# Paged attention in 37 even rounds, with key pages loaded over all partitions

## The chip, the core and the metric

The kernel runs on one core of one Trainium2 chip. The metric is the device time of one execution in microseconds (us).

TensorE multiplies, VectorE, ScalarE and GpSimd work on elements, and the sync queue (SP) issues the transfers; the engines run apart from each other and meet at semaphores. `eng.wait_ge(s, v)` holds an engine's queue until semaphore `s` has reached `v`; `.then_inc(s, 1)` raises it when the instruction is done. Each queue works strictly in the order in which the program lists its instructions, so a wait holds everything behind it.

## The reference

One inference step of a two-layer decoder trunk, for a prompt of 512 tokens and 8 sample sequences of 4 new tokens. The change touches layer 0's mixer: an input projection gives the gates of a short convolution, and q, k and v of an attention with 8 heads of 64. The prompt attends to itself; each sample attends to 2,048 past keys, which lie in 16 pages of 128 rows, found by a page table.

```python
def fox_attend(q, k, v, cq, ck, q_pos, k_pos):
    s = jnp.einsum('bqhd,bkhd->bhqk', q, k, preferred_element_type=jnp.float32) * (HEAD_DIM ** -0.5)
    s = s + (jnp.transpose(cq, (0, 2, 1))[:, :, :, None] - jnp.transpose(ck, (0, 2, 1))[:, :, None, :])
    s = jnp.where(k_pos[None, :] <= q_pos[:, None], s, -jnp.inf)
    p = jax.nn.softmax(s, axis=-1)
    return jnp.einsum('bhqk,bkhd->bqhd', p.astype(v.dtype), v)

# fox_sample: the past keys and values, page by page
k_all = jnp.concatenate([k_pool[page_table].reshape(bsz, p_len, h, d).astype(k_new.dtype), k_new], axis=1)
v_all = jnp.concatenate([v_pool[page_table].reshape(bsz, p_len, h, d).astype(v_new.dtype), v_new], axis=1)

# ab_inputs: gates of the short convolution
yc, new_hist = causal_dwconv(gc * hv, hist, conv_w)
y_a = gb * yc
```

Behind it come the output projection, a ConvFFN, a Conformer module and a second ConvFFN.

## The kernel before

Activations stay in SBUF with the channels on the partitions and 544 token columns (512 prompt, 32 sample). Dense projections run slab by slab: SP loads a slab of weights, ScalarE rounds it to a high part, GpSimd forms the low part (L622, L635), and TensorE makes three products per tile (high x high, high x low, low x high) into a pair of PSUM banks (L1577). All of the attention lies between the q, k, v slabs and the output projection. There four kinds of work are woven into one list of 150 steps (`NSTEP = NPAGE + VLAG`, 128 + 22), which each engine's program walks in its own order:

- **Key pages, in groups of four** (32 groups; batch b has groups 4b to 4b + 3). SP loads page i of a group onto partitions 32i to 32i + 31, four rows of 2 KB on each (L450). VectorE transposes the whole group in 32x32 blocks by one instruction of 2,048 columns (`keys_turned`, L1204). TensorE multiplies by `q_blk` with 128 small matmuls (`score_group`, L1683), ScalarE copies the raw scores (`scored`, L810), TensorE turns them back (`keys_back`, L1691), and VectorE adds the key bias (`logits`, L1215). There are four buffers of a group; SP loads group n + 4 when the scores of group n are done.
- **Softmax per batch.** `new_scores` and `new_logits` (with the reduce L1226) add the new keys, `max_turn`, `biggest`, `max_spread` and `shift` (L1238) subtract the maximum, ScalarE takes the exponents (L837), `total` (L1244) and `exp_sums` (L1723) add them, `inverse` inverts.
- **Value pages.** TensorE multiplies two pages every second step, 22 steps behind their keys (`value_page`, L1738, with the new values at L1734), `values` scales (L1261), `own_heads` (L1746) and `placed` put the result in its place. There are six buffers of a page.
- **Prompt blocks**, 32 of them (8 heads x 4 row blocks of 128 to 512 columns), one every second step in steps 0 to 63: `block_score` (L1766), `bias` on VectorE (L1185 to L1191), `block_exp` on ScalarE (L824), `block_inverse` (L1197), `block_scaled` on GpSimd (L642), `block_turn` (L1776), `block_turned`, `block_value` (L1787), and per head `c_spread` (L1754), `spread` (L830) and `head_cum`; per pair of heads `attended` copies the result out of PSUM (L1169).
- **Gate slabs**, 12 in 48 quarters of 12 matmuls of 272 columns (`gate_quarter`, L1815), from step 68 on: 36 quarters up to step 127 and 12 behind it. When a slab's last quarter is done, VectorE scales the result (`gate_out`, L1031). For the second of each three slabs it also forms the convolution's input, with the copy L1298 and six multiply-adds (L1311 to L1315); behind the third, ScalarE and VectorE split the result into high and low (`gate_low`, L1323).

A score group waits for its transposed keys and for the logits of the group before it. Each engine's program is written out; the order in it decides what a late piece of work holds up.

## Time and profile before

| | us |
|---|---|
| median of 3 runs | 1747.86 (1734.99 to 1752.03) |
| the profiled execution, its own time | 1736.88 |
| its span, first to last instruction | 1735.2 |
| TensorE matmul busy in the span | 1560.2 (90%) |
| TensorE weight loads | 1421.3 (82%) |
| VectorE, ScalarE, GpSimd busy | 829.0 (48%), 526.6 (30%), 599.8 (35%) |
| score matmuls L1683, busy | 70.5 |
| key transposes L1204 | 73.4 (32 of 2.3) |

Busy time overlaps between engines; only the chain, or the idle time of the engine that paces a stage, says what time is worth. The granted clock of TensorE is given as a share of full speed: 1.00 is 2.4 GHz, 0.50 is 1.2 GHz, and means in between are mixtures of the two. "issue" is time in which an engine waited for nothing that the profile shows.

### The profile page before, as it was taken

The numbers are of one execution on the slowest core, as the hardware profiler recorded it, in microseconds if no ns is written. First come the engines' busy times: TensorE is split into PE (matmuls) and PEld (weight loads), VectorE is DVE, ScalarE is ACT, GpSimd is POOL, SyncE is SP. The second block draws the span as 40 slices with busy tenths as digits, with TensorE's granted clock in tenths as the row PEclk, the third lists the DMA queues.
The fourth block names the chain that finished last, engine by engine and source line by source line (L and its number), as shares of the span: only waits on it lengthen the run. The fifth ranks groups of instructions, "written<-read, shape, count | busy, mean of one in ns | idle before, by whom it ended". The sixth has DMA issues, their size and how long they took to land.

```text
span 1735.2 us, 38515 instructions
## 1 busy us (share of the span) xinstructions
PE 1560.2 (90%) x15516; PEld 1421.3 (82%) x15516; DVE 829.0 (48%) x1382; ACT 526.6 (30%) x853; POOL 599.8 (35%) x322
## 2 busy tenths in 40 slices
PE   4996889878787999999999998888589999999998
PEld 4994455466666999999999997778379999999998
DVE  5537554535543354420344229999744544024421
ACT  3463222211111332222222354424254333122221
POOL 3312121201112345544545325223023555445442
PEclk9996676798888999999999999889799999999999
DMA  5415576688845323223232322111022332332222
GB/s 155 112 53 152 129 173 162 157 222 230 221 153 176 86 73 97 78 80 109 80 91 61 102 83 61 37 36 48 1 61 65 92 97 65 93 107 75 79 72 76
DMA packets 239075, 177.84 MB, mean 102 GB/s; under 512 B 9944, under 2 KB 202920, under 8 KB 238872
## 3 DMA queue, kind: packets, MB, share of 16 engines
q1 hardware_dynamic: 238812, 175.61, 36.6%
q8 instruction: 90, 1.47, 0.4%
q0 software_dynamic: 144, 0.52, 0.1%
q14 instruction: 29, 0.24, 0.0%
HBM read 170.93 MB, written 6.02 MB: 102 GB/s over the span
## 4 chain that ended last, share of the span: by engine, by line
PE 74%; DVE 13%; issue 7%; ACT 3%; SPq 1%; DMA 1%; DVEq 1%; POOL 0%; ACTq 0%; POOLq 0%
PE banks L1577 55%; PE banks L1815 4%; PE banks L1683 4%; DVE prod L1505 2%; PE banks L1766 2%; PE banks L1738 2%; PE banks L1787 2%; DVE tmp L1524 1%; DVE sg L1524 1%; PE banks L1691 1%; PE banks L1776 1%; PE banks L1754 1%; DVE sb L1185 1%; PE banks L1971 1%; DVE yc L1510 1%
## 5 line engine op out<-in xcount | busy, mean ns | idle before, releaser
L622 POOL TENSOR_TENSOR w_l<-w_raw,w_h 128x1024 fp32r<-128x1024 f32 (+2 forms) x196 | 448.0, 2287 | 425.6 <-ACT w_h L733 405.9
L1577 PE MATMUL banks<-xa_h,w_h 128*128 128x272 f32 x1856 | 392.9, 293 | 31.9 <-DVE ua L1031 24.2
L1577 PE MATMUL banks<-xa_h,w_l 128*128 128x272 f32 x1856 | 388.9, 291 | 0.0
L1577 PE MATMUL banks<-xa_l,w_h 128*128 128x272 f32 x1856 | 387.3, 291 | 0.0
L1577 PEld LDWEIGHTS banks<-xa_h,w_h 128*128 128x128 f32 x1856 | 298.0, 192 | 36.0 <-DVE ua L1031 26.7
L1577 PEld LDWEIGHTS banks<-xa_l,w_h 128*128 128x128 f32 x1856 | 296.6, 192 | 0.0
L1577 PEld LDWEIGHTS banks<-xa_h,w_l 128*128 128x128 f32 x1856 | 294.5, 192 | 0.0
L733 ACT ACTIVATE w_h<-w_raw 128x1024 fp32r<-128x1024 f32 (+2 forms) x193 | 185.3, 960 | 163.2 <-PE banks L1577 162.5
L1577 PE MATMUL banks<-h_h,w_h 128*128 128x272 f32 x960 | 201.9, 292 | 8.7 <-DVE h_l L1546 8.7
L1577 PE MATMUL banks<-h_h,w_l 128*128 128x272 f32 x960 | 200.2, 290 | 0.0
L1577 PE MATMUL banks<-h_l,w_h 128*128 128x272 f32 x960 | 199.7, 290 | 0.0
L1386 DVE TENSOR_TENSOR x<-banks,x 128x544 f32 x48 | 34.8, 725 | 272.9 <-PE banks L1577 272.9
L1577 PEld LDWEIGHTS banks<-h_h,w_h 128*128 128x128 f32 x960 | 152.8, 191 | 10.5 <-issue 7.7
L1577 PEld LDWEIGHTS banks<-h_l,w_h 128*128 128x128 f32 x960 | 152.9, 191 | 0.0
L1577 PEld LDWEIGHTS banks<-h_h,w_l 128*128 128x128 f32 x960 | 151.5, 191 | 0.0
L693 POOL TENSOR_TENSOR sr<-sl,r_all 128x544 f32<-128x544 f32 x44 | 59.9, 1362 | 232.8 <-ACT sl L914 232.8
L914 ACT ACTIVATE sl<-cv 128x544 f32<-128x544 f32 x44 | 29.0, 659 | 276.4 <-DVE cv L1437 276.3
L642 POOL TENSOR_SCALAR sb<-sb,small 128x128 f32<-128x128 f32 (+3 forms) x32 | 34.7, 1085 | 164.8 <-DVE small L1197 164.8
L635 POOL TENSOR_TENSOR w_l<-w_raw,w_h 128x1024 fp32r<-128x1024 f32 x12 | 29.3, 2447 | 180.1 <-ACT w_h L794 180.1
L1031 DVE TENSOR_TENSOR gate<-banks,r_all 128x544 f32<-128x544 f32 x44 | 31.8, 724 | 111.9 <-PE banks L1577 106.2
L1683 PE MATMUL banks<-k_grp,q_blk 32*8 32x128 f32 x4096 | 70.5, 322 | 15.1 <-issue 7.5
L1442 DVE TENSOR_TENSOR tmp<-banks,sr 128x544 f32<-128x544 f32 x44 | 31.9, 725 | 107.2 <-POOL sr L693 107.2
(268 smaller groups left out, 2056.1 us busy)
## 6 DMA issues: line engine op xcount, KB each, us to landing
w_raw<-in_w_up SPq DMA_DIRECT2D x88, 512.0 KB, 3.7
k_grp<-in_cache_k SPq DMA_DIRECT2D x128, 256.0 KB, 5.2
v_pg<-in_cache_v SPq DMA_DIRECT2D x128, 256.0 KB, 4.7
w_raw<-in_w_in SPq DMA_DIRECT2D x24, 512.0 KB, 5.4
w_raw<-in_w_down SPq DMA_DIRECT2D x32, 384.0 KB, 3.2
w_raw<-in_w_pw SPq DMA_DIRECT2D x24, 512.0 KB, 3.8
w_raw<-in_w_down SPq DMA_DIRECT2D x32, 320.0 KB, 3.1
w_raw<-in_w_out SPq DMA_DIRECT2D x8, 512.0 KB, 4.4
```

What stands on the lines that cost most here:

```text
L622: g.tensor_tensor(w_l[:, slot, 0:n], w_raw[:, slot, 0:n], w_h[:, slot, 0:n].bitcast(F32), ALU.subtract).then_inc(s_lo, 1)
L693: g.tensor_tensor(sr[:, j // 2, :], sl[:, j // 2, :], r_all[:, :], ALU.mult)\
L733: A(w_h[:, slot, 0:n], w_raw[:, slot, 0:n], ACT.Copy).then_inc(s_hi, 1)
L1386: V.tensor_tensor(halves(flat(x[:, ds(m, 1), :])), gview(q % 2), halves(flat(x[:, ds(m, 1), :])), ALU.add).then_inc(s_xnew, 1)
L1505: V.tensor_tensor(prod[:, :, :].rearrange("p (b t) k -> p b t k", t=NT)[:, :, t, :], ue(t, t + CC), taps[:, ds(c, 1), :].to_broadcast([P, ...
L1524: V.scalar_tensor_tensor(yp, u[:, b, 0:TP - n], w, yp, ALU.mult, ALU.add).then_inc(s_dve, 1)
L1577: ins = mm(out[:, half, 0:HT], w, v[:, half * HT:(half + 1) * HT], start=first and t == 0 and n == 0, stop=last and t == phase.tiles - 1 a ...
L1683: ins = mm(raw_scores[32 * c:32 * c + 8, i, :], q_blk[32 * i:32 * i + 32, c, part, b, :], keys[32 * i:32 * i + 32, 4 * c + part, :, :], st ...
L1738: ins = mm(bank[0][32 * c:32 * c + 8, 0:P], pr[:, b % 2, p, c * 8:c * 8 + 8], v_pg[n % VS][:, c * P:(c + 1) * P], start=False, stop=p == P ...
L1766: mm(p_bank[:, 0:n], qkv[rows, h // 2, w * P:(w + 1) * P], qkv[rows, 4 + h // 2, 0:n], start=True, stop=True)\
L1787: ins = mm(pv_bank[rows, w * P:(w + 1) * P], v_tok[:, kb, h * HD:(h + 1) * HD], pt[:, k % 2, kb * P:(kb + 1) * P], start=kb == 0, stop=kb ...
L1815: ins = mm(pair[1][:, half, 0:HT], w, v[:, half * HT:(half + 1) * HT], start=t == 0 and n == 0, stop=t == DC - 1 and n == 2)
```

## The change

The 150 steps become 37 rounds (`NROUND = NGRP + LAG`, 32 + 5). A round has one key group, four value pages (from round 5 on), one prompt block (rounds 0 to 31) and at times half a gate slab.

- A key page is loaded over all 128 partitions, one row of 2 KB on each; a group is four such pages side by side. The transposes become four per group, of 512 columns each (`key_turned`), spread over VectorE's round. The matmuls of `score_group` keep their number and shape; the score columns come in another order, which `scored` undoes by a rearranged output.
- Gate slabs are worked off in 24 halves of 24 matmuls, 272 columns each: 20 halves in rounds 5 to 31, one in each of rounds 32 to 35. A half goes into columns 128 to 399 of PSUM bank 0 or 1, beside the raw scores, which now share their columns with the scores turned back. So a half waits for the logits of its round, and VectorE takes each half out by itself.
- `attended` moves from VectorE to ScalarE.
- The order of work in a round is new on every engine. The four loops over rounds below are, in this order, those of SP, ScalarE, VectorE and TensorE.

```diff
-VLAG = 22
-NSTEP = NPAGE + VLAG
+LAG = 5
+ROWS_IN = {0: (0, 1, 2, 3), 1: (4, 5, 6), 2: (7, 8, 9)}
+NROUND = NGRP + LAG
-GATES0 = 68
...
+def gate_halves():
+    out, done = {}, 0
+    for n in range(4, NROUND):
+        upto = (n - 3) * 20 // (NGRP - 4) if n < NGRP else 20 + (n - NGRP + 1)
+        out[n] = list(range(done, min(24, upto)))
+        done = min(24, upto)
...
-        raw_scores, key_scores = four[:, :, 0:P], four[:, :, P:2 * P]
+        raw_scores = key_scores = four[:, :, 0:P]
+        gate_bank = [banks[:, n, P:P + HT] for n in range(2)]
...
-                sp.dma_start(k_grp[slot][32 * i:32 * i + 32, :, :],
-                             a["cache_k"][0, ds(at, 1)].rearrange("z (a j) h d -> j (z a) (h d)", j=32))\
+                sp.dma_start(k_grp[slot][:, i, :], a["cache_k"][0, ds(at, 1)].rearrange("a k h d -> (a k) (h d)"))\
                   .then_inc(s_k[slot], 16)
...
+            for n in range(NROUND):
+                for j in range(4):
+                    if n and n + 3 < NGRP:
+                        key_page(4 * (n + 3) + j)
+                    if n >= LAG - 1 and n - LAG + 1 < NGRP:
+                        value_page(4 * (n - LAG + 1) + j)
...
+                for q in halves_of.get(n, ()):
+                    if q % 2 == 0 and q // 2 + 2 < 12:
+                        gate_load(q // 2 + 2)
...
+            for n in range(NROUND):
+                if n < NGRP:
+                    scored(n)
+                if 2 <= n < BLOCKS + 2:
+                    block_turned(n - 2)
+                if n % 4 == 0 and n < BLOCKS:
+                    spread(n // 4)
+                if 1 <= n <= BLOCKS:
+                    block_exp(n - 1)
+                if n % 4 == 0 and 1 <= n // 4 <= NB:
+                    batch_exps(n // 4 - 1)
+                if n % 8 == 1 and n > 1:
+                    attended(n // 8 - 1)
...
-                V.transpose(k_grp[n % KS][:, :, :].rearrange("p a x -> p (a x)"),
-                            k_grp[n % KS][:, :, :].rearrange("p a x -> p (a x)")).then_inc(s_tk, 1)
+                V.transpose(k_grp[slot][:, i, :], k_grp[slot][:, i, :]).then_inc(s_tk, 1)
...
+                dst = uh if t else uc
+                cols = slice(half * HT, half * HT + HT)
+                dve.wait_ge(*((s_slab, s + 1) if half else (s_gp, g + 1)))
+                V.tensor_tensor(dst[:, cols], gate_bank[half], r_all[:, cols], ALU.mult).then_inc(s_free if half else s_gh, 1)
...
+            for n in range(NROUND):
+                b, p, more = n // 4, n % 4, n + 1 < NGRP
+                if p == 1 and b >= 2:
+                    values(b - 2)
+                if p == 0 and 1 <= b <= NB:
+                    biggest(b - 1)
+                if more:
+                    key_turned(4 * n + 4)
+                if p == 0 and 1 <= b <= NB:
+                    shift(b - 1)
+                if 1 <= n <= BLOCKS:
+                    block_inverse(n - 1)
+                if n < NGRP:
+                    logits(n)
+                if more:
+                    key_turned(4 * n + 5)
...
+                if n < BLOCKS:
+                    bias(n)
+                if p == 3 and n < NGRP:
+                    new_logits(b)
+                if more:
+                    key_turned(4 * n + 6)
+                if p == 0 and 1 <= b <= NB:
+                    total(b - 1)
+                for q in halves_of.get(n, ()):
+                    gate_out(q)
+                    if q % 6 == 5:
+                        gate_low(q // 6)
+                if more:
+                    key_turned(4 * n + 7)
...
-                pe.wait_ge(s_tk, n + 1)
+                pe.wait_ge(s_tk, 4 * n + 4)
                 if n:
                     pe.wait_ge(s_lg, n)
...
+            def gate_half(q, n):
+                g, half = q // 2, q % 2
+                s, j, at = gates_s0 + g, g % 2, slice(half * HT, half * HT + HT)
+                pe.wait_ge(s_lo, s + 1)
+                if n < NGRP:
+                    pe.wait_ge(s_lg, n + 1)
...
+            for n in range(NROUND):
+                b, p = n // 4, n % 4
+                values_at = 4 * (n - LAG)
+                if n < NGRP:
+                    score_group(n)
+                if values_at >= 0:
+                    value_page(values_at)
+                    value_page(values_at + 1)
+                if 2 <= n < BLOCKS + 2:
+                    block_turn(n - 2)
+                if p == 0 and 1 <= b <= NB:
+                    max_turn(b - 1)
+                if p == 1 and b >= 2:
+                    own_heads(b - 2)
+                if p == 2 and 1 <= b <= NB:
+                    exp_sums(b - 1)
+                if n < NGRP:
+                    keys_back(n)
...
+                if p == 0 and n < BLOCKS:
+                    c_spread(b)
+                if p == 0 and 1 <= b <= NB:
+                    max_spread(b - 1)
+                if n < BLOCKS:
+                    block_score(n)
+                for q in halves_of.get(n, ()):
+                    gate_half(q, n)
+                if p == 3 and n < NGRP:
+                    new_scores(b)
+                if values_at >= 0:
+                    value_page(values_at + 2)
+                    value_page(values_at + 3)
+                if 2 <= n < BLOCKS + 2:
+                    block_value(n - 2)
```

## Rows read from the trace of the kernel before

**Rows 1.** The page, part 4: the chain, shares of the span by engine and line.
```profile
PE banks L1577 55%; PE banks L1815 4%; PE banks L1683 4%; DVE prod L1505 2%; PE banks L1766 2%; PE banks L1738 2%; PE banks L1787 2%; DVE tmp L1524 1%; DVE sg L1524 1%; PE banks L1691 1%; PE banks L1776 1%; PE banks L1754 1%; DVE sb L1185 1%; PE banks L1971 1%; DVE yc L1510 1%
```
**Rows 2.** Stretches: us; busy PE, PEld, DVE, ACT, POOL; granted clock, transfer share, GB/s.
```profile
144.74:188.78 44.04, 39.08 (x638) 24.14 (x639) 32.26 (x57) 10.97 (x29) 9.76 (x9) 0.73 0.53 148
188.78:339.37 150.59, 135.77 (x2245) 78.57 (x2244) 78.44 (x156) 35.67 (x90) 27.69 (x26) 0.65 0.67 163
339.37:513.90 174.53, 139.03 (x3200) 113.51 (x3203) 83.55 (x117) 23.68 (x35) 24.64 (x12) 0.88 0.76 202
513.90:556.58 42.68, 30.00 (x347) 25.34 (x339) 16.47 (x30) 7.46 (x9) 11.97 (x5) 0.88 0.60 184
```
**Rows 3.** TensorE's waits, 144.74 to 556.58: us in total, times, longest.
```profile
PE banks L1723 <- DVE small L1244: 8.6, 4, 3.0
...
PE banks L1683 <- DVE sc_b L1215: 7.4, 2, 3.7
PE banks L1734 <- DVE own L1261: 6.7, 3, 5.0
PE banks L1776 <- DVE sb L1185: 5.0, 10, 0.9
...
PE banks L1754 <- ACT pt L818: 4.3, 4, 1.3
...
PE banks L1738 <- DMA v_pg<-in_cache_v: 1.9, 2, 1.6
```
**Rows 4.** Pieces of the chain in order: start, us, what.
```profile
361.12 5.17 issue
...
366.90 3.02 PE banks L1815 x12
...
373.76 0.55 PE banks L1738 x16
...
376.06 1.70 PE banks L1815 x12
...
418.45 4.39 issue
```
**Rows 5.** Three shorter stretches, columns as in rows 2.
```profile
237.00:238.00 1.00, 0.00 (x0) 0.00 (x0) 0.32 (x2) 1.00 (x3) 0.06 (x1) 1.00 1.01 229
239.00:240.00 1.00, 1.00 (x34) 0.42 (x34) 1.00 (x1) 0.44 (x1) 0.51 (x1) 0.50 1.04 203
428.00:438.00 10.00, 10.00 (x305) 8.48 (x297) 6.82 (x7) 1.48 (x3) 3.45 (x2) 1.00 0.38 100
```
**Rows 6.** Groups by line and shape: busy us, mean ns, idle before and releaser.
```profile
L1204 DVE STREAM_TRANSPOSE k_grp<-k_grp 128x2048 f32<-128x2048 f32 x31 | 71.1, 2295 | 0.0
...
L1787 PE MATMUL banks<-pt,v_tok 128*64 128x128 f32 x160 | 35.6, 376 | 0.0
...
L810 ACT ACTIVATE s_t<-banks 128x512 f32<-128x512 f32 x32 | 19.1, 597 | 108.9 <-PE banks L1683 108.9
...
L1323 DVE TENSOR_TENSOR h_l<-ug,h_h 128x544 fp32r<-128x544 f32 x4 | 7.2, 1796 | 7.7 <-ACT h_h L842 7.7
L1185 DVE SCALAR_TENSOR_TENSOR sb<-banks,small,cb 128x512 f32<-128x512 f32 x8 | 6.0, 750 | 4.8 <-PE banks L1766 4.8
L1031 DVE TENSOR_TENSOR uh<-banks,r_all 128x544 f32<-128x544 f32 x8 | 5.8, 725 | 32.9 <-PE banks L1815 32.9
L1226 DVE TENSOR_REDUCE small<-sc_b 128x32 f32<-128x544 f32 x4 | 4.4, 1090 | 0.1
```
**Rows 7.** Transfers, 131 to 136 us (keys alone), 545 to 550: packets, MB, share.
```profile
q1 hardware_dynamic: 603, 1.10, 106.7%
...
q1 hardware_dynamic: 2937, 1.62, 108.2%
```
**Rows 8.** The chain behind a gate branch, before the score group at 396.58.
```profile
391.32 2.23 DVE ext_a L1298
...
396.14 0.30 DVE sc_b L1215
```

## What the change will do to the time

> **What bounds the kernel now.** I read the page's chain first [rows 1]: 55% of the span goes by the dense projections of L1577, which this change does not touch; TensorE's lines of the attention follow. So the question is local: how long is the paged attention, from the first score group (144.74 us) to the first matmul of the output projection (556.58 us), 411.84 us in all?
>
> I cut that stretch where score groups 0, 4 and 16 start and at 513.90, some 11 us behind the start of the last one, and asked for busy time and clock of each piece [rows 2]. Groups 4 to 15 carry the prompt blocks, two each, and no gate matmuls: (339.37 - 188.78) / 12 = 12.5 us per group, TensorE busy 90% of it, but at a mean clock of 0.65. Groups 16 to 31 carry the gate matmuls: 174.5 / 16 = 10.9 us per group, clock 0.88, busy 80%. I split the 411.8 us into three terms. Busy time is 39.1 + 135.8 + 139.0 + 30.0 = 343.9. Multiplied by the clock of its piece it is 28.5 + 88.2 + 122.3 + 26.4 = 265.4: what the same work takes at full clock. The difference, 78.5, is the surcharge for the low clock; the rest, 67.9, is TensorE idle. The other queues are below that: VectorE is busy 210.7 of 411.8, the transfer queues 53 to 76% [rows 2].
>
> Where does the idle time lie? The waits of TensorE [rows 3] name exponent sums (8.6 us), the scaled values (6.7), the logits behind the gate branch (7.4), and waits put down to "issue": the chain has five pieces of them between groups 15 and 29, 18 us in all, the two largest 5.17 and 4.39 us [rows 4]. In these nothing that the profile shows is late; they lie beside transfer queues at a share near 1, so I take them for TensorE's own instructions arriving late, which is an inference.
>
> What moves the clock? At 237 us TensorE stood still for one microsecond, and the granted clock went from 1.00 (2.4 GHz) to 0.50 (1.2 GHz) two microseconds later [rows 5]. It then stayed at 0.50 although TensorE was busy without a gap, with score groups, transposes and short block matmuls. Within a run of twelve gate matmuls it comes back: 3.02 us for twelve after a drop, 1.70 for twelve nine microseconds later [rows 4]. So the full clock is lost by short idle and regained by dense matmuls.
>
> **The change, part by part.** *Work.* Every score, value, block and gate matmul is still there in the same number and shape; a gate half is 24 matmuls of 272 columns where two quarters were 24 of the same. The 265.4 us stay. There is one prompt block per round for 32 rounds instead of two per group for 16, and 20 of 24 gate halves lie in rounds 4 to 31. The first effect is on the clock: dense matmuls now come in 20 of 28 rounds, and no piece of 150 us is without them.
>
> *Key transposes.* One of 2.30 us becomes four of 512 columns. With no fixed part they would cost 4 x 0.57 = 2.30; a fixed part as large as that of a bias row (0.75 us for 512 columns, so at most 0.75 each) gives 3.0. I take 0.68 each, 2.7, which adds 0.4 us a round to VectorE [rows 6]. VectorE is half idle, so this is free by itself; its place is not. The next score group waits for the fourth transpose, and that one now stands behind the gate output, which waits for the gate half of the same round.
>
> *Copies.* Four prompt copies leave VectorE for ScalarE, busy 78 of 412 us [rows 2]: nothing. The copy of the raw scores gets a rearranged output of the same size; between no cost and 32 times its own 0.6 us I take nothing, since it lies beside value matmuls.
>
> *Key loads.* Keys alone moved 1.10 MB in 5 us, 220 GB/s, with the queues at 1.07; output weights, written over all partitions, 1.62 MB in 5 us, 324 GB/s, at 1.08 [rows 7]. A key page of 262 KB goes from 1.19 us of all queues to 0.81, so four of them from 4.8 to 3.2 us per round. A round must move eight pages and some weights: about 8 us of transfers before, 7 after, against a round of over 12: hidden in both. The Trainium skill (SBUF — State Buffer, Door 1: The DMA port swizzle) says that a load onto 32 partitions reaches 8 of 16 ports; by its ratio of two, an estimate, four pages would go from 4.8 to 2.4 us. The trace agrees in direction, 220 against 324 GB/s, a ratio of 1.5. The sum is the same by both, since the loads are hidden.
>
> *Idle time removed.* The exponent sums are asked for two rounds after VectorE could add them (8.6 gone); the values are scaled first thing in a round (6 of 6.7 gone); block_turn runs a whole round after its softmax (5.0 + 4.3 of [rows 3] gone); the old wait behind the branch (7.4) is counted anew below; the issue waits halve, because the queues are less full (9 gone, between 0 and 18); 1.9 for a late value page. Of 67.9 remain about 26.
>
> *Idle time added.* A VectorE chain is compared with what TensorE has left to do behind the gate half: a pair of value pages (0.55) and the block value (35.6 us / 32 = 1.1), some 1.6 us [rows 4, 6].
> - Round 3 of each four: new_scores is behind the gate half, and new_logits waits for it. Then VectorE has 0.2 + 1.1 (reduce) + 0.68 + 0.4 (half output) + 0.68 = 3.1, with latencies 3.4, against 1.6: 1.8 idle x 8 = 14.
> - Round 0: the gate half waits for the logits, these for block_inverse, this for block_exp, which stands on ScalarE behind the copy of c_spread. About 1.3 x 7 = 9.
> - The other rounds with a half: the same wait without c_spread, 0.4 x 20 = 8.
> - Rounds with no half (8 beside the first four): VectorE's 7 to 8 us of work stands against 6 to 7 us of TensorE at full clock: 2 x 8 = 16.
> - The gate branch (t = 1): 0.4 + 0.7, a copy of 2.23 from 391.32 and taps until 396.14, 2.6 more [rows 8], then the transpose: 6.6 against 1.6, 5.0 x 3 = 15. Its copy takes 2.2 us for 32 columns, since it starts beside GpSimd's split.
> - gate_low: 0.4 + 0.7 + 0.65 (ScalarE) + 1.8 + 0.68 = 4.3, so 2.7 x 3 = 8 [rows 6].
> Together 70, so idle time is 26 + 70 = 96.
>
> *Surcharge.* The four rounds before the gates stay mostly at the low clock as now, with one block less each: 8. Then each of the longer waits costs a drop, as the one at 237 us did. In the third piece the surcharge was 16.7 us for eight drops (counted in windows like [rows 5]), 2.1 each, with gate work never far away. Now the next dense work is most of a round off: some 7 us at half speed, 3.5 lost. Candidates are 8 rounds of kind 3, 6 of branch or gate_low, and one or two others: 15 x 3.5 = 52. Together 60, against 78.5.
>
> **Sum.** 265.4 + 96 + 60 = 421.4, against 411.8: 10 us longer. The profiled execution goes from 1735.2 to 1745 us of span. Its own time is 1736.9, 11 below the median of 1747.9, which takes over the difference: about 1757.
>
> **Rivals.** *Slower.* The place is the end of the round: the fourth transpose behind the gate output. If VectorE's order makes also the rounds 0 and those without a half drop the clock, there are 22 drops: 8 + 77 = 85; with issue waits unchanged, 33 + 70 idle (more of the old waits stay). 265 + 103 + 85 = 453, 42 longer: 1790. It decides from about 17 drops on. For it: the second piece, where full rounds of transposes and scores ran at 0.50. Against: it had no dense work. Chance 0.34.
>
> *Faster by the clock.* Dense work in most rounds holds 2.4 GHz over the waits of kind 3, ten drops remain (35 + 8), and added idle is 50, because queued work covers some waits: 265 + 76 + 43 = 384, 27 shorter: 1721. For it: from 428 to 438 us the clock stood at full through a whole group [rows 5]. Chance 0.17.
>
> *Faster by the transfers.* If the pages paced groups 16 to 31 (share 0.76 over the piece, waits for them in the shape of issue), 1.5 us per group falls away, 24 in all: 1724. (By the port rule of the Trainium skill's SBUF — State Buffer, Door 1, it would be 2.4 us per group and 38 in all, an estimate.) Against: only 1.9 us of TensorE's waits name a page. Chance 0.11. That the new layout does not speed the loads is a case within the forecast, since they are hidden.
>
> **How the numbers follow.** The forecast has the remaining 0.38. Its own range is 1741 to 1773, from issue waits removed or not (9 either way) and two drops more or fewer. For eight in ten I reach to both sides' cases: 1716 to 1796. Faster by over 1% is the two faster rivals, 0.28; slower by over 1% is 0.34; within 1%, about what a measurement of this kernel can tell from no change, 0.38.
>
> **What would show it.** Right: score groups start 11.5 to 13 us apart in even rounds; score waits name the transpose (key_turned) and are longest behind a branch; the clock over rounds 4 to 31 is 0.80 to 0.87; VectorE's transposes sum to 85 to 90 us; issue waits are under 10 us. Wrong: a clock over 0.9 (then the drops are too many), a mean clock under 0.75, or large waits that name a page.

## The result, and the profile after

The changed kernel takes 1751.7 us (median of 20 runs, 1744.5 to 1762.3) against 1739.15 for the kernel before in as many runs: a ratio of 1.0074 with a 95% interval of 1.0055 to 1.0093. It is 12.6 us slower: a small difference, but one that the interval keeps clear of zero, and inside the 1% that was set as the bound of no change. The forecast was 10 us slower. The experiments below show that this sum is right partly by luck: the key layout gave back more than was forecast, and the new rounds cost more.

Page of the changed kernel: busy time by engine, the score matmuls and the key transposes (busy, mean ns | idle time before them), and the loads of keys and values (KB each, median us from issue to landing).

```profile
PE 1544.8 (88%) x15516; PEld 1418.0 (81%) x15516; DVE 839.1 (48%) x1486; ACT 527.3 (30%) x857; POOL 600.6 (34%) x322
...
L1699 PE MATMUL banks<-k_grp,q_blk 32*8 32x128 f32 x4096 | 72.5, 334 | 82.1 <-DVE k_grp L1205 81.4
...
L1205 DVE STREAM_TRANSPOSE k_grp<-k_grp 128x512 f32<-128x512 f32 x128 | 86.9, 694 | 0.1
...
k_grp<-in_cache_k SPq DMA_DIRECT2D x128, 256.0 KB, 3.9
v_pg<-in_cache_v SPq DMA_DIRECT2D x128, 256.0 KB, 3.3
```

Stretches of the changed kernel, cut at score groups 0, 4 and 16 and at the first matmul of the output projection (572.00 us): length, busy time of PE, PEld, DVE, ACT and POOL, then granted clock, DMA share and GB/s. They answer to [rows 2].

```profile
145.22:191.86 46.64, 34.17 (x595) 21.02 (x595) 24.60 (x50) 5.11 (x13) 3.86 (x4) 0.54 0.49 162
191.86:332.44 140.58, 113.06 (x2334) 81.20 (x2334) 75.53 (x161) 27.70 (x60) 25.94 (x19) 0.79 0.59 187
332.44:572.00 239.56, 186.25 (x3492) 139.07 (x3493) 118.83 (x251) 45.38 (x93) 43.26 (x30) 0.81 0.53 168
145.22:572.00 426.78, 333.48 (x6420) 241.30 (x6421) 218.96 (x460) 78.20 (x166) 73.06 (x52) 0.78 0.55 174
```

Worked as in the prediction, piece by piece (busy time times clock is the content, the rest of busy time the surcharge, length less busy time the idle time), the stretch is 18.5 + 89.3 + 150.9 = about 259 of content, 15.7 + 23.7 + 35.4 = about 75 of surcharge, and 12.5 + 27.5 + 53.3 = 93.3 idle. Cut in the same way, at the start of the first matmul of the output projection (556.23 us; the prediction took 556.58), the stretch of before is 411.5 us. The new one is 15.3 us longer and starts 0.5 us later; behind it the rest of the span is 4.9 us shorter (1174.1 against 1179.0), so the span grows by 10.9, from 1735.2 to 1746.1.

The waits of TensorE in the changed kernel (us in total, times, longest), answering to [rows 3]; the 17.0 in the first line is the start of group 0, before the stretch:

```profile
PE banks L1699 <- DVE k_grp L1205: 81.4, 27, 17.0
PE banks L1760 <- DVE own L1261: 8.0, 1, 8.0
PE banks L1752 <- issue: 5.7, 4, 3.2
PE banks L1780 <- ACT cb L835: 4.4, 8, 0.7
PE banks L1828 <- issue: 3.2, 5, 0.7
PE banks L1707 <- issue: 1.7, 2, 1.3
PE banks L1699 <- issue: 0.7, 1, 0.7
```

Waits put down to "issue" are 11.3 us in all. But the 3.2 of them at the first matmul of a gate half (L1828) are waits for the logits, which `gate_half` asks for: each of the five ends 0.1 us after the logits of its round. At 338.92 us:

```profile
338.52 0.29 DVE L1215 TENSOR_TENSOR sc<-banks,key_bias 128x128 f32<-128x128 f32 x1
338.92 0.57 PE L1828 MATMUL banks<-xa_h,w_h 128*128 128x272 f32 x1 [0.69 <-issue]
```

So 8.1 us are left of the kind that was 18.0 us before.

Two thirds of the idle time, 64.4 of 93.3 us, now stand before score groups and name the key transpose. No group of waits like this existed before. The round that begins at 369.5 us shows how it comes about. The rows are VectorE's, with the idle time before an instruction in brackets:

```profile
378.88 0.75 DVE L1185 SCALAR_TENSOR_TENSOR sb<-banks,small,cb 128x512 f32<-128x512 f32 x1 [0.88 <-PE banks L1780]
379.67 0.29 DVE L1188 TENSOR_TENSOR sb<-sb,causal 128x128 f32<-128x128 f32 x1
379.99 0.69 DVE L1191 TENSOR_REDUCE small<-sb 128x1 f32<-128x512 f32 x1
384.18 0.18 DVE L1222 TENSOR_TENSOR sc<-banks,nbias 32x32 f32<-32x32 f32 x1 [3.50 <-PE banks L1717]
384.39 1.08 DVE L1226 TENSOR_REDUCE small<-sc 128x32 f32<-128x544 f32 x1
385.39 0.70 DVE L1205 STREAM_TRANSPOSE k_grp<-k_grp 128x512 f32<-128x512 f32 x1
386.01 0.40 DVE L1291 TENSOR_TENSOR uh<-banks,r_all 128x272 f32<-128x272 f32 x1
386.34 0.69 DVE L1205 STREAM_TRANSPOSE k_grp<-k_grp 128x512 f32<-128x512 f32 x1
```

VectorE stands idle for 3.50 us, because `new_logits` (L1222) waits for matmuls that stand behind the gate half on TensorE. Two key transposes, which need only pages whose loads were issued over 25 us earlier, are queued behind it. The fourth starts at 386.34, and the score group at 387.08, 1.91 us after TensorE ran dry.

### The profile page after: what moved, and what is told of

Its sections match the earlier page's. It is cut to its first block, busy times and chain, and to the rows that moved or that the text cites. A ratio compares the mean times of both kernels' runs of the same rounds, so it can differ in the third digit from the quotient of the medians.

```text
span 1746.1 us, 38650 instructions
## 1 busy us (share of the span) xinstructions
PE 1544.8 (88%) x15516; PEld 1418.0 (81%) x15516; DVE 839.1 (48%) x1486; ACT 527.3 (30%) x857; POOL 600.6 (34%) x322
## 4 chain that ended last, share of the span: by engine, by line
PE 73%; DVE 14%; issue 7%; ACT 3%; DVEq 1%; DMA 1%; SPq 1%; POOL 0%; ACTq 0%; POOLq 0%
PE banks L1586 54%; PE banks L1828 5%; PE banks L1699 4%; DVE k_grp L1205 2%; PE banks L1752 2%; DVE prod L1514 2%; PE banks L1780 1%; DVE tmp L1533 1%; DVE sg L1533 1%; PE banks L1707 1%; PE banks L1790 1%; PE banks L1768 1%; DVE yc L1519 1%; PE banks L1812 1%; PE banks L1919 1%
## 5 line engine op out<-in xcount | busy, mean ns | idle before, releaser
L1699 PE MATMUL banks<-k_grp,q_blk 32*8 32x128 f32 x4096 | 72.5, 334 | 82.1 <-DVE k_grp L1205 81.4
L1699 PEld LDWEIGHTS banks<-k_grp,q_blk 32*8 32x8 f32 x4096 | 47.1, 84 | 103.1 <-DVE k_grp L1205 72.2
L807 ACT ACTIVATE s_t<-banks 128x512 f32<-128x512 f32 x32 | 19.1, 598 | 230.5 <-PE banks L1699 230.5
L1205 DVE STREAM_TRANSPOSE k_grp<-k_grp 128x512 f32<-128x512 f32 x128 | 86.9, 694 | 0.1
## 6 DMA issues: line engine op xcount, KB each, us to landing
w_raw<-in_w_down SPq DMA_DIRECT2D x32, 384.0 KB, 3.2
```

The costliest lines, as they stand in the source:

```text
L1205: V.transpose(k_grp[slot][:, i, :], k_grp[slot][:, i, :]).then_inc(s_tk, 1)
L1699: ins = mm(raw_scores[32 * c:32 * c + 8, i, :], q_blk[32 * i:32 * i + 32, c, part, b, :], keys[32 * i:32 * i + 32, 4 * c + part, :, :], st ...
```

## The experiments

Each kernel was timed beside the kernel before. "Against the changed kernel" below is worked out from the two ratios to the kernel before, times 1740 us. Falls of the clock are counted in windows of 1 us over the stretch, each from 2.4 GHz (granted clock at 0.9 or more) to 1.2 GHz: 16 in the kernel before, 21 in the changed one. In the table, content is left out, since it is 259 to 270 us in all kernels but the two with added matmuls. The stretch and what follows it are read from one profiled execution of each kernel, the ratio from all its runs.

| kernel | ratio to before, 95% interval | stretch | idle | surcharge | falls |
|---|---|---|---|---|---|
| before | 1 | 411.5 | 68.0 | 75.6 | 16 |
| changed | 1.0074 (1.0055 to 1.0093) | 426.8 | 93.3 | 73.4 | 21 |
| e4: key layout alone | 0.9888 (0.9840 to 0.9936) | 396.6 | 57.2 | 71.3 | 13 |
| e9: changed, old key layout | 1.0180 (1.0129 to 1.0231) | 440.7 | 105.3 | 73.8 | 21 |
| e11: before, half value loads | 0.9902 (0.9870 to 0.9934) | 401.3 | 64.3 | 67.4 | 15 |
| e1: fourth transpose ahead of gate output | 0.9882 (0.9836 to 0.9927) | 397.4 | 72.5 | 65.0 | 18 |
| e2: new scores ahead of the half | 1.0018 (0.9988 to 1.0047) | 428.9 | 91.2 | 77.7 | 21 |
| e3: both moves | 0.9827 (0.9782 to 0.9871) | 394.3 | 70.5 | 64.8 | 18 |
| e5: e3, logits first | 0.9826 (0.9791 to 0.9861) | 385.7 | 62.9 | 61.3 | 16 |
| e7: changed, dense work in the waits | 0.9985 (0.9957 to 1.0013) | 418.1 | 68.0 | 56.0 | 17 |
| e8: e3, dense work in the waits | 0.9883 (0.9850 to 0.9916) | 396.6 | 51.6 | 55.2 | 12 |
| e10: e5, all key transposes ahead of the softmax | 0.9696 (0.9669 to 0.9722) | 362.3 | 44.6 | 54.0 | 13 |

Here idle time and surcharge are those of the whole stretch by its own mean clock, which moves them by 1 to 3 us against a sum over pieces.

### The key layout by itself, in the old order and in the new (e4, e9)

e4 makes this edit to the kernel before, with its one transpose of 2048 columns left alone; e9 undoes the same lines in the changed kernel.

```diff
-                sp.dma_start(k_grp[slot][32 * i:32 * i + 32, :, :],
-                             a["cache_k"][0, ds(at, 1)].rearrange("z (a j) h d -> j (z a) (h d)", j=32))\
+                sp.dma_start(k_grp[slot][:, i, :], a["cache_k"][0, ds(at, 1)].rearrange("a k h d -> (a k) (h d)"))\
...
-                A(s_t[:, :, :], raw_scores, ACT.Copy).then_inc(s_stc, 1)
+                A(s_t[:, :, :].rearrange("p g (a j) -> p a g j", j=32), raw_scores.rearrange("p a (g j) -> p a g j", j=32),
+                  ACT.Copy).then_inc(s_stc, 1)
...
-                b, keys = n // 4, k_grp[n % KS][:, :, :].rearrange("p a (b j) -> p b a j", j=32)
+                b, keys = n // 4, k_grp[n % KS][:, :, :].rearrange("p g (b j) -> p b g j", j=32)
```

> The kernel before with the key layout alone changed: a key page goes over all 128 partitions, four side by side, the transpose stays one of 2048 columns at its old place, the scores come in the new order and the copy behind them undoes it. Forecast's theory: key loads take about 1.5 times less queue time and are hidden in both, so within 5 us of the kernel before. Rival (transfers pace groups 16 to 31, seen as waits of the form issue): 15 to 25 us shorter, with those issue waits of 18 us at most 5. A second rival: the rearranged copy on ScalarE is slow, its mean rises from 0.6 us, and the kernel gets slower.

> The changed kernel with the key layout of the kernel before: each key page on 32 partitions, the copy of the scores plain, all else (rounds, order, four transposes of 512 columns) as changed. Theory T (the new layout is worth some 19 us because the transfer queues hold up TensorE in waits of the form issue, as the layout alone showed in the kernel before, 1723 against 1743): 15 to 20 us slower than the changed kernel, near 1768, issue waits of the stretch about 18 us instead of 9. Theory O (the gain belongs to the old order, where all pages of a group came in one burst; the even rounds spread them): within 5 us of the changed kernel.

The layout alone makes the kernel before 19.5 us faster, which is the rival's 15 to 25 and not the forecast's "within 5"; the issue waits keep 7.1 us, though, where the rival had at most 5. Taken back out of the changed kernel it costs 18.4 us, as theory T said. By the intervals each of the two numbers is good to 8 or 9 us, and within that the layout is worth the same in both orders. All else that changed (the rounds, their order, the four small transposes) costs 31 us, of which the layout hides 19. The copy of the raw scores with its rearranged output has the same mean, 598 ns against 597. The stretch of e4:

```profile
145.39:542.03 396.64, 339.44 (x6418) 237.56 (x6419) 210.68 (x359) 77.53 (x162) 73.57 (x52) 0.79 0.58 187
```

The DMA share of the stretch goes from 0.69 to 0.58. Keys alone, the case of [rows 7], now move 305 GB/s at a share of 0.90:

```profile
131.00:136.00 5.00, 0.00 (x0) 0.00 (x0) 3.58 (x7) 4.19 (x8) 2.90 (x2) 0.50 0.90 305
```

Per share that is 339 GB/s, against 220 / 1.07 = 206 before, a ratio of 1.65. The Trainium skill (SBUF — State Buffer, Door 1: The DMA port swizzle) counts 8 of 16 ports for 32 partitions, a ratio of two; the measurement lies between that and the 1.5 that the prediction took from the output weights.

TensorE's waits of the form issue fall from 18.0 us to 7.1 in the old order; in the new order they are 23.0 us with the old layout and 11.3 with the new (19.7 and 8.1 without those at L1828). These waits stand at fixed instructions. The one ahead of the last 8 matmuls of score group 18 is 5.17 us in the kernel before:

```profile
366.29 0.61 PE L1683 MATMUL banks<-k_grp,q_blk 32*8 32x128 f32 x8 [5.17 <-issue]
```

and 2.31 us in e4, at the same 8 matmuls:

```profile
361.52 0.40 PE L1683 MATMUL banks<-k_grp,q_blk 32*8 32x128 f32 x8 [2.31 <-issue]
```

What TensorE waited for can be seen in the transfer queues of the kernel before at 363.5 to 364 us, in the middle of the stall (packets, MB, share of 16 engines):

```profile
q1 hardware_dynamic: 50, 0.09, 99.9%
q8 instruction: 1, 0.02, 17.6%
```

It is the only packet of the instruction queue from 361 to 366.2 us. TensorE went on at 366.29, 2.3 to 2.8 us after it, with the data queue at a share of 0.96 to 1.19 up to 365. The prediction had inferred from the full queues that TensorE's own instructions arrive late. This packet and the fixed places support that. So do the other stalls. The five of the kernel before end at 344.31, 366.29, 386.84, 422.84 and 477.62 us, and packets of the instruction queue lie in the half microseconds from 341.5, 363.5, 384.0, 420.0 and 474.5: each 2.3 to 3.1 us ahead of the end. In e4 the six such stalls have theirs 1.7 to 2.8 us ahead. There are 50 such packets in the stretch, in either kernel, and most have no stall behind them. The profile does not say for which engine a packet is, and no run took one away, so it isn't shown beyond that.

### Half the value bytes left out (e11)

From the seventh page on, only 256 of the 512 columns of a value page are loaded; the rest of the buffer is stale, and 16 MB less are moved.

```diff
-                sp.dma_start(v_pg[n % VS][:, :], a["cache_v"][0, ds(at, 1)].rearrange("a k h d -> (a k) (h d)"))\
+                w = 4 * P if n < VS else 2 * P
+                sp.dma_start(v_pg[n % VS][:, 0:w], a["cache_v"][0, ds(at, 1)].rearrange("a k h d -> (a k) (h d)")[:, 0:w])\
```

> The kernel before with half the bytes of each value page left out from the seventh page on (256 of 512 columns are loaded, the rest of the buffer keeps what it had; no wait, matmul or order is changed). It moves 16 MB less through the transfer queues. Theory T (TensorE's waits of the form issue, 18 us of the stretch, come with full transfer queues): they fall below 5 and the kernel gets 15 to 25 us faster, as with the key layout, though no wait names a page in either. Rival (those waits have nothing to do with the queues, and the key layout helped in another way): they stay at 15 to 18 us and the time within 5 us of the kernel before.

The kernel is 17 us faster, as theory T said, but the issue waits stay at 15.6 us, as its rival said. The stall in group 18 is 2.39 us, and the one in a value page, 4.39 us in [rows 4], is still there:

```profile
418.09 0.82 PE L1739 MATMUL banks<-v_pg,pr 128*8 128x128 f32 x11 [4.29 <-issue]
```

In e4 that stall is 0.97. The DMA share of the stretch is 0.58 in both. So both halves of theory T can't be right as put: fewer bytes make this kernel faster, but the mean share of the queues doesn't set the issue waits. The loads onto 32 partitions are what e4 took away and e11 kept; that they are what lengthens the stalls is argued from these two runs. How e11 saved its 17 us is not settled: the stretch of its profiled execution is 10.2 us shorter, idle time fell by 3.7 us and the surcharge by 8.2, and no single wait carries them.

### The order at the round's end (e1, e2, e3)

The first hunk is e1, on VectorE, the second e2, on TensorE; e3 has both.

```diff
+                if more:
+                    key_turned(4 * n + 7)
                 for q in halves_of.get(n, ()):
                     gate_out(q)
                     if q % 6 == 5:
                         gate_low(q // 6)
-                if more:
-                    key_turned(4 * n + 7)
...
-                for q in halves_of.get(n, ()):
-                    gate_half(q, n)
                 if p == 3 and n < NGRP:
                     new_scores(b)
+                for q in halves_of.get(n, ()):
+                    gate_half(q, n)
```

> The changed kernel with one move: on VectorE the fourth key transpose of a round stands ahead of the gate output, the gate branch and gate_low, and not behind them. The score group still waits for the gate output of the round before, since they share a bank. Theory A (waits at the round's end cost their own time, and each of the longer ones costs a clock drop of 3.5 us on top): the score groups' waits for the transpose, 64 us in the stretch, fall to about 20, six long waits behind branch and gate_low are gone, and six of 15 drops with them: 64 - 20 = 44 less idle, less some 15 that reappear as waits for the gate output, and 6 x 3.5 = 21 less surcharge, so about 50 us shorter than the changed kernel, near 1702. Rival B (the drops come from elsewhere, the surcharge of 75 us stays): only the idle time moves, 25 to 30 shorter. Rival C (VectorE's lateness is carried on into the next round's logits, for which the gate half waits): under 10 us shorter, with waits of the same size at the gate half.

> The changed kernel with one move: on TensorE the new tokens' scores (L1717) of every fourth round stand ahead of the gate half, so that new_logits on VectorE no longer waits for the half. Theory A: the eight waits of kind 3 lose 1.8 us each, 14 in all, and their eight drops of 3.5 us go for the most part: 14 + 20 = about 34 us shorter than the changed kernel, near 1718. Rival B (short waits of 2 us do not make the drops): 14 shorter and the surcharge unchanged. Rival C (new_logits is late for another reason): under 5.

> The changed kernel with both moves, the fourth transpose ahead of the gate output and the new scores ahead of the gate half. Theory A: idle time in the stretch falls from 93 to about 50, and of 15 drops some three remain, surcharge from 75 to about 35: about 80 us shorter than the changed kernel, near 1670, and the clock of the stretch over 0.87. Rival B (surcharge stays at 75): about 40 shorter, 1710, the clock about 0.78. Rival C (VectorE itself is late): under 20.

Against the changed kernel e1 is 33 us faster, e2 10, and both together 43: they add, within the 6 to 9 us that each number is good to. One move of one transpose more than pays for the whole loss. Three of the waits of e1, over the stretch without group 0:

```profile
PE banks L1699 <- DVE k_grp L1205: 29.7, 12, 3.9
...
PE banks L1699 <- DVE uc L1291: 4.0, 2, 2.0
PE banks L1699 <- DVE uh L1291: 4.0, 2, 2.0
```

64.4 us have become 29.7, where about 20 was expected. Another 8.0 us name the gate output (L1291), which was foreseen with some 15. So the mechanism is right, and rival C falls. But the size is nearer to rival B each time: theory A had 50, 34 and 80 us, rival B 25 to 30, 14 and 40. The surcharge falls by 8 us in e1 and 9 in e3, not by 21 and 40, and the falls of the clock only from 21 to 18. It looks as if the clock falls at the next wait when one is gone; the counts fit that, and no run shows it. In e2 the profiled execution lies 13 us above the median of its runs, so its surcharge isn't read; its waits before score groups at the end of a batch with a half went from 1.9 us to between 0 and 1.0.

### Dense work put in the waits (e7, e8)

Added to the changed kernel (e7) and to e3 (e8):

```diff
+            def warm(n, halves):
+                long = any(q % 6 in (3, 5) for q in halves)
+                count = 20 if long else 8 if n % 4 == 3 or not halves else 0
+                if not count:
+                    return
+                pe.wait_ge(s_lg, n + 1)
+                for k in range(count):
+                    mm(banks[:, 2, P:P + HT], xa_h[:, 0, 0:P], xa_h[:, 0, 0:HT], start=True, stop=True)
...
                 if 2 <= n < BLOCKS + 2:
                     block_value(n - 2)
+                if 4 <= n < NGRP - 1:
+                    warm(n, halves_of.get(n, ()))
```

> The changed kernel with useless dense matmuls (272 columns, into a free part of bank 2) where TensorE would wait for the fourth transpose: 20 of them in rounds with the gate branch or gate_low, 8 in the rounds of kind 3 and those with no half. They replace idle time and need 2.8 and 1.1 us at the full clock. Theory A (each wait costs a clock drop on top of itself): the clock of the stretch rises from 0.78 to over 0.85, the surcharge on the rest of the work falls from 73 to 40 to 50 us, and the time falls by 15 to 30 in spite of the added work, to about 1730. Rival B (the clock does not follow these waits): the surcharge stays at 70 to 75, and the time rises by what overshoots the waits, 0 to 15 us.

> The same useless dense matmuls in the kernel with both moves, where most long waits are already gone (idle 70, surcharge 65). Theory A (waits make the drops): little is left to cover, so within 10 us of the kernel with both moves, either way: added work of some 30 us against a surcharge that falls by as much at best. Rival B (the clock wants dense work as such, whatever the waits are): the surcharge falls below 40 and the time by 10 or more.

216 matmuls whose result nobody reads make the changed kernel 15 us faster. No work of VectorE is moved; TensorE's waits are only filled:

```profile
146.30:564.39 418.09, 350.13 (x6636) 263.25 (x6637) 220.85 (x460) 78.28 (x166) 74.04 (x52) 0.84 0.57 178
```

The clock of the stretch rises from 0.78 to 0.84, the surcharge falls from 73.4 to 56.0, and idle time by 25. Content is 294 instead of 260, so of 43 us gained 34 are given back to the added work, and the stretch is 8.7 us shorter in this execution. Rival B falls. In this edit less idle time and more dense work are one and the same; but e1 and e10 added no work, and their surcharge fell with idle time too (by 8.4 and 19.4 us against the changed kernel). So less idle time goes with a higher clock in either way. With the waits mostly gone (e8) the same fill is a loss of about 10 us against e3, at the edge of theory A's bound: the two intervals leave between 0 and 19, and all four runs of e8 (from 1720.3 us up) are slower than the four of e3 (to 1716.7). Its surcharge falls too, by 9.6, and not below 40 as the rival of e8 had it, and the work costs more. Filling is worth less than removing.

### VectorE's order in the whole round (e5, e10)

The first hunk makes e5 of e3, both together make e10.

```diff
-                if 1 <= n <= BLOCKS:
-                    block_inverse(n - 1)
                 if n < NGRP:
                     logits(n)
+                if 1 <= n <= BLOCKS:
+                    block_inverse(n - 1)
...
+                if more:
+                    key_turned(4 * n + 6)
+                    key_turned(4 * n + 7)
                 if n < BLOCKS:
                     bias(n)
                 if p == 3 and n < NGRP:
                     new_logits(b)
-                if more:
-                    key_turned(4 * n + 6)
...
-                if more:
-                    key_turned(4 * n + 7)
```

> The kernel with both moves, and on VectorE the logits of a round ahead of block_inverse of the block before (which waits for block_exp on ScalarE). The forecast put 8 + 9 us of idle time on this wait, in the rounds with a half and those that begin a block row. Theory A: 5 to 17 us of idle time gone and one or two drops, so 5 to 20 us shorter than the kernel with both moves. Rival B (the keys_back transposes end later than block_exp, so the order of the two is free): within 3 us.

> The kernel with both moves and the logits first, and on VectorE the third and fourth key transposes of a round directly behind the second, ahead of the softmax of the prompt block (bias), the new logits and the gate output. Theory A (what is late is the order on VectorE, not its load: it is busy 214 of 386 us): no wait of TensorE names a transpose any more outside the start, where some 29 us are left in the kernel without this move; with two or three clock drops less 25 to 40 us shorter than that kernel, 1670 to 1685, idle time of the stretch about 35. Rival B (VectorE has work at every moment of the short rounds, so the wait only changes its name to logits, own or the block's softmax): under 10 us shorter.

e5 cannot be told from e3 in time (0.9826 and 0.9827). Its stretch is 8.6 us shorter in the profiled execution with 7.6 us less idle time, but that execution of e3 was the slowest of its four, so this doesn't decide between theory and rival.

e10 is 3.0% faster than the kernel before, 66 us faster than the changed one, and the fastest kernel here. Its waits over the stretch (lines after the moved ones are one lower than in the changed kernel):

```profile
PE banks L1751 <- issue: 12.0, 5, 3.3
PE banks L1759 <- DVE own L1261: 7.9, 1, 7.9
PE banks L1698 <- DVE k_grp L1205: 5.5, 5, 2.5
```

Of the 64.4 us of waits for a transpose 5.5 are left. VectorE's work is 213 us against 214 in e5. So its order was late and not its load, as theory A had it. The size fell short: 23 us gained against e5 are just under its 25 to 40 (1688.2 us against 1670 to 1685), with 44.6 us of idle time where it had 35, and the surcharge gave back only 7. The issue waits, 15 us in all, are now the largest group.

## Why the prediction was right, step by step

The time was right (+10 forecast, +12.6 measured), and so was the likeliest case. The absolute figure of 1757 us was 5 too high: it was built on a median of before from three runs (1747.9), which is 1739.15 in twenty. Part of the match is luck. By its own terms the forecast had the key layout at 9 us gained (the issue waits) and the rounds at 19 lost; measured, the layout gains 18 to 20 and the rounds lose 31. Both are short by about 10, in opposite directions. Of the three terms of the sum, content was forecast unchanged at 265 and is 259; idle time was 96 and is 93; the surcharge was 60 and is 75. By pieces the stretch is 5 us longer than forecast: 15 more of surcharge, 7 less of content, 3 less of idle time. The rest of the span, forecast unchanged, gave 4.9 us back.

**Idle time added** came where it was put in the rows of the branch, of gate_low and of the rounds with no half; the other three rows are off. Summed from the waits before score groups, and in the last row before the block scores (4.4) and the gate half (the 3.2 of above):

| step | forecast | measured |
|---|---|---|
| gate branch (three rounds) | 5.0 x 3 = 15 | 5.40, 5.51, 6.16 = 17.1 |
| gate_low | 2.7 x 3 = 8 | 3.30, 3.27, 3.27 = 9.8 |
| rounds with no half | 2 x 8 = 16 | 1.2 to 3.9, together 18.8 |
| round 3 of four, behind the half | 1.8 x 8 = 14 | 1.9 x 4 = 7.7 |
| the first four rounds | none | 2.3 to 2.7 x 4 = 10.1 |
| logits and block_inverse (rounds 0 and others) | 9 + 8 = 17 | 4.4 + 3.2 = 7.6 |

Two counts were wrong. A round 3 has a half and a score group behind it in only four of eight cases (`gate_halves` leaves rounds 7 and 11 empty, round 3 is too early, and 31 has no group behind it). The first four rounds, in which VectorE has all its softmax work and no half to hide it, were taken as before. The one is 6 us too much and the other 10 too little, and the logits row is 9 too much, so that the sum of 70 comes out at 71: the total is better than its parts.

The gate branch has the forecast's size, but in two of three rounds not by the forecast's copy. The copy beside GpSimd's split took 2.27 us only in the last of the three, and 0.18 in the others. There another small instruction of the branch was running beside the split (GpSimd, from 259.21 us for 2.89) and took 2.33 us in place of 0.25:

```profile
257.32 0.18 DVE L1302 COPY ext_a<-uc 128x32 f32<-128x32 f32 x1
...
258.88 0.25 DVE L1319 SCALAR_TENSOR_TENSOR ug<-ext_a,params,ug 128x32 f32<-128x32 f32 x1
...
259.83 2.33 DVE L1319 SCALAR_TENSOR_TENSOR ug<-ext_a,params,ug 128x32 f32<-128x32 f32 x1
```

**Idle time removed** was right for the exponent sums, the scaled values and block_turn: none of them is among the waits any more, and the 8.0 us at the last batch (L1760) answer to 8.6 before, which stood among the 26 left. The issue waits were forecast to halve from 18, and without those that are waits for the logits they are 8.1; the reason given, less full queues, is not borne out by the share as such: e11 has the queue share of e4 and keeps 15.6.

**Key transposes**: 694 ns against 0.68 us taken, 86.9 us in all within the 85 to 90 named. **Copies**: the copy of the raw scores cost nothing more, as put; the move of `attended` was not run by itself.

**Key loads** are the step that failed. They were put down as hidden, with only the issue waits touched (9 us in the sum). Their measured worth is 18 to 20 us, in either order. The trace of before held the hint, in the rival's own words: waits in the shape of issue beside full queues. The rival "faster by the transfers" had 24 us and 0.11. It was close in size, and it was covered by the other error. Its mechanism, pages that pace each of groups 16 to 31, is not what the runs show: e4 shortened four stalls at fixed instructions and removed a fifth. Because groups 16 to 31 have no wait that names a page, its effect was priced at the few microseconds of such waits. Of the 14.9 us that the stretch of e4 lost, 10.8 are idle time (all of it issue waits) and 4.3 surcharge.

**The surcharge** is the term that was mis-sized. The first four rounds cost 15.7 instead of 8: each begins behind a wait, and the clock reached 2.4 GHz only once in them, for 3 us. From round 4 on it was 52, from 15 drops of 3.5, and is 59.1 in 20 falls, 3.0 each. The rival "slower" said that it decides from about 17 drops on; with 21 falls in the stretch it did not, because a fall cost less and the idle time stayed at 93, not 103. Its threshold was the mistake.

**What would show it**, in turn: from round 4 on score groups start 12.4 us apart in the mean, within 11.5 to 13, but single distances go from 7.1 to 20.4, so the rounds are even in work and not in time. Waits that name the transpose, longest behind a branch: as said. Clock over rounds 4 to 31: 0.80 from its two pieces, at the low end of 0.80 to 0.87. Issue waits under 10 us: 8.1 of their kind, 11.3 with those at L1828.

The whole of the change, by experiment: key layout -19, rounds and order +31, together +12, against 12.6 measured.

## What to carry to other kernels

Before moving work into fewer, larger rounds, write down for each in-order engine what stands behind its first wait in the round: work that the bound engine needs next and whose inputs are long there (here the key transposes) belongs ahead of every wait. The new rounds cost 31 us, and moving three calls on VectorE and one on TensorE made the same rounds 33 us faster than the old steps with the same layout (0.9696 against 0.9888 of before). And don't price a transfer only at the waits that name it: these were 1.9 us here, and the layout was worth 19. A kernel with that edit alone gives the price.

## What the runs showed of the hardware

**The clock falls at short waits too.** In the changed kernel between 240 and 242 us no wait is longer than 0.70 us, but TensorE is busy only 0.46 and 0.40 of these two microseconds; from 242 the clock goes down and stays at 1.2 GHz until 246, through most of a gate half of 24 dense matmuls. The last column but two is the granted clock:

```profile
239.00:240.00 1.00, 1.00 (x3) 0.58 (x3) 0.34 (x1) 0.00 (x0) 0.00 (x0) 0.84 1.00 311
240.00:241.00 1.00, 0.46 (x4) 0.27 (x2) 0.59 (x1) 0.73 (x2) 0.00 (x0) 1.00 0.85 268
241.00:242.00 1.00, 0.40 (x2) 0.21 (x2) 0.54 (x4) 1.00 (x3) 0.14 (x1) 1.00 1.01 302
242.00:243.00 1.00, 0.90 (x6) 0.93 (x7) 0.96 (x3) 0.11 (x1) 1.00 (x1) 0.87 0.29 88
243.00:244.00 1.00, 1.00 (x7) 1.00 (x6) 0.97 (x3) 0.00 (x0) 0.43 (x1) 0.50 0.08 16
```

The same place in a round, the one that begins a block row (copy of c_spread), stands before the falls at 291, 339 and 393 us. That may be why taking the long waits away gave back so little of the surcharge: the kernel had other, shorter ones ready. That it is these waits which cause those falls is read from their place; no run took them away.

**Useless matmuls can pay**: 216 of them, 34 us of content, made a kernel 15 us faster.

**Stalls that name nothing follow the instruction queue.** In the order of the kernel before, TensorE stalls at the same four instructions with either key layout, 2.2 to 4.5 times as long with the loads onto 32 partitions (5.17 us against 2.31, 4.39 against 0.97). The fifth stall, 2.37 us at 386.84, is gone with the new layout. Ahead of the end of all five, by 2.3 to 3.1 us, lies a packet of the instruction queue. That the stall is a wait for that packet is likely and not shown.

**One VectorE instruction is held beside GpSimd's split.** In each of the three gate branches one instruction of VectorE took 2.27 to 2.83 us where its like took 0.18 to 0.75, beside a GpSimd instruction of 2.34 to 2.89 us; which one it was changed with the timing.
